# The feed-forward's transposed input is evicted by two engines, the work around the last chunks is dealt out anew, and the last gate products come in halves

## What was changed

The odd groups of the h2 transposes are evicted by VectorE (`tensor_scalar`) and the even ones by ScalarE, each with a semaphore of its own. The list of fillers is dealt out anew from chunk 7 to the end of the retention loop: x's last block starts a chunk earlier, the steps of convolutions 12 to 15 are interleaved over chunks 8 to 11, the h2 groups and the output halves of chunks 15 to 17 change places, and output row 11 moves into the list. The orders on the four engines follow. In the third pass of the feed-forward, the gate and up products of the last block are done in two parts of 256 columns each, and the down products of rows 12 and 13 stand between those of the second part. Each row is centered right behind its own statistics; the last row is centered in halves, and the last two are finished in halves at the end.

```diff
-    F[8] = [x(3, 0, 2), x(3, 2, 4), x(3, 4, 6) + ada(7), x(3, 6, 8)]
-    for n, i in ((9, 12), (11, 15)):
-        c = conv(i)
-        F[n] = [[c[0]], [], [c[1]], [c[2]]]
-    c, d = conv(13), conv(14)
-    F[10] = [[c[0]], [c[1]], [c[2], d[0]], [d[1], d[2]]]
+    F[7][3] += x(3, 0, 2)
+    F[8] = [x(3, 2, 4), x(3, 4, 6), x(3, 6, 8) + ada(7), [("c1", 12)]]
+    F[9] = [[("c2", 12)], [("c1", 13)], [("c3", 12)], [("c2", 13)]]
+    F[10] = [[("c1", 14)], [("c3", 13)], [("c2", 14)], [("c1", 15)]]
+    F[11] = [[("c3", 14)], [], [("c2", 15)], [("c3", 15)]]
     for n in (12, 13, 14):
         a, b = out(2 * n - 24), out(2 * n - 23)
         F[n] = [[a[0]], [a[1]], [b[0]], [b[1]]]
     a, b = out(6), out(7)
-    F[15] = [h2(0, 0, 2), h2(0, 2, 3), [a[0]] + h2(0, 3, 4) + [a[1]], h2(0, 4, 5) + [b[0]] + h2(0, 5, 6) + [b[1]]]
-    a, b = out(8), out(9)
-    F[16] = [[a[0]], [a[1]] + h2(0, 6, 8), [b[0], b[1]] + h2(1, 0, 2), h2(1, 2, 4)]
-    F[17] = [h2(1, 4, 5), h2(1, 5, 8), out(10), []]
+    F[15] = [h2(0, 0, 2), h2(0, 2, 4), [a[0]], [a[1]] + h2(0, 4, 5) + [b[0]] + h2(0, 5, 6) + [b[1]]]
+    a, b, c, d = out(8), out(9), out(10), out(11)
+    F[16] = [[a[0]], h2(0, 6, 7) + [a[1]] + h2(0, 7, 8), [b[0]], [b[1]] + h2(1, 0, 1)]
+    F[17] = [h2(1, 1, 2) + [c[0]] + h2(1, 2, 3), [c[1]] + h2(1, 3, 5), h2(1, 5, 6) + [d[0]] + h2(1, 6, 8) + [d[1]], []]
...
+        P.append(("out", 12 + fi))
+    extra = {3: [("out", 15), ("h2", 2, 0)], 4: [("h2", 2, 1), ("h2", 2, 2)], 5: [("h2", 2, 3), ("norm", 15)],
...
-    for fi in range(7):
-        P.append(("gu", k, len(loads) - 7 + fi, 2, fi, 3))
-        k += 1
-        if fi % 2 == 0:
-            P.append(("dn", 2, 8 + fi // 2))
-    P.extend(("dn", 2, n) for n in range(12, 16))
+    for part in (1, 2):
+        for fi in range(7):
+            P.append(("gu", k, len(loads) - 7 + fi, 2, fi, 3, part))
+            k += 1
+            if part == 1 and fi % 2 == 0:
+                P.append(("dn", 2, 8 + fi // 2))
+            if part == 2 and fi in (2, 5):
+                P.append(("dn", 2, 12 + fi // 3))
+    P.extend(("dn", 2, n) for n in range(14, 16))
     return P, loads
+
+
+PART = {0: slice(0, 512), 1: slice(0, 256), 2: slice(256, 512)}
...
+        a_done = {(gi, b, t): max(k for k in range(len(GU)) if GU[k][1] == gi and GU[k][3] == b and PART[GU[k][4]].start <= 128 * t) + 1
+                  for gi in range(3) for b in range(4) for t in range(4)}
...
-                    e.wait_ge(s["act_h2"], it[1] + 1)
+                    e.wait_ge(s[("act_h2", "dve_h2")[it[1] % 2]], it[1] // 2 + 1)
...
             def gate_up(k):
-                li, gi, fi, b = GU[k]
-                w, pb = wslot(li), 2 * (k % 2)
+                li, gi, fi, b, part = GU[k]
+                w, pb, cs = wslot(li), 2 * (k % 2), PART[part]
+                ncol = cs.stop - cs.start
                 e.wait_ge(d_wgu[w], wcount(li))
                 if gi == 0:
-                    e.wait_ge(s["act_h2"], 8 * (b + 1))
+                    e.wait_ge(s["act_h2"], 4 * (b + 1))
+                    e.wait_ge(s["dve_h2"], 4 * (b + 1))
                 if k == 1:
                     e.wait_ge(s["act_sg"], NT)
                 if k >= 2:
                     e.wait_ge(s["dve_a"], k - 1)
                 for gu in range(2):
                     for kc in range(8):
-                        ins = e.matmul(ps[pb + gu], lhsT=wgu[w][:, gu, kc, :], rhs=h2T[b][:, kc, :], start=(kc == 0), stop=(kc == 7))
+                        ins = e.matmul(ps[pb + gu][:, 0:ncol], lhsT=wgu[w][:, gu, kc, :], rhs=h2T[b][:, kc, cs],
+                                       start=(kc == 0), stop=(kc == 7))
                     ins.then_inc(s["pe_gu"], 1)
...
-                    h2_evac(it[1], ring(it))
+                    if it[1] % 2 == 0:
+                        h2_evac(it[1], ring(it))
...
+            def h2_evac(g, bk):
+                tb, dc = divmod(g, 8)
+                e.wait_ge(s["dve_m2"], 2)
+                e.wait_ge(s["pe_h2"], g + 1)
+                e.tensor_scalar(out=h2T[tb][:, dc, :], in0=ps[bk], scalar1=mod2[:, dc:dc + 1], scalar2=mod2[:, 8 + dc:9 + dc],
+                                op0=ALU.mult, op1=ALU.add).then_inc(s["dve_h2"], 1)
...
             def glu(k):
-                li, gi, fi, b = GU[k]
+                li, gi, fi, b, part = GU[k]
+                cs = PART[part]
+                ncol = cs.stop - cs.start
                 e.wait_ge(s["pe_gu"], 2 * k + 2)
                 e.wait_ge(s["act_si"], k + 1)
-                e.tensor_tensor(out=aT[:, b, fi, :], in0=ps[2 * (k % 2) + 1], in1=sgate[k % 4], op=ALU.mult).then_inc(s["dve_a"], 1)
-
+                e.tensor_tensor(out=aT[:, b, fi, cs], in0=ps[2 * (k % 2) + 1][:, 0:ncol], in1=sgate[k % 4][:, 0:ncol],
+                                op=ALU.mult).then_inc(s["dve_a"], 1)
...
-            def finish_x2(n):
-
+            def center_half(n, half):
+                hs = slice(half * 512, (half + 1) * 512)
                 e.wait_ge(s["dve_mv2"], n + 1)
+                e.wait_ge(d_out[n % 4], 16 * (n // 4))
+                e.scalar_tensor_tensor(out=xn3[n % 4][:, hs], in0=R[n][:, hs], scalar=l2[n % 2]["mv"][:, 0:1], in1=lng[:, hs],
+                                       op0=ALU.subtract, op1=ALU.mult).then_inc(s["dve_lng2"], 1)
+
+            def finish_half(n, half):
+                hs = slice(half * 512, (half + 1) * 512)
+                xh = xn3[n % 4][:, hs]
                 e.wait_ge(s["pl_rstd2"], n + 1)
-                e.wait_ge(d_out[n % 4], 16 * (n // 4))
-                for half in range(2):
-                    hs = slice(half * 512, (half + 1) * 512)
-                    xh = xn3[n % 4][:, hs]
-                    e.scalar_tensor_tensor(out=xh, in0=R[n][:, hs], scalar=l2[n % 2]["mv"][:, 0:1], in1=lng[:, hs], op0=ALU.subtract,
-                                           op1=ALU.mult).then_inc(s["dve_lng2"], 1)
-                    e.wait_ge(s["dve_lng2"], NT - 2 + 2 * (n - NT + 2) + half + 1)
-                    e.scalar_tensor_tensor(out=xh, in0=xh, scalar=l2[n % 2]["rstd"][:, 0:1], in1=lnb[:, hs],
-                                           op0=ALU.mult, op1=ALU.add).then_inc(s["dve_last"], 1)
+                e.wait_ge(s["dve_lng2"], n + 1 if n < NT - 1 else NT + half)
+                e.scalar_tensor_tensor(out=xh, in0=xh, scalar=l2[n % 2]["rstd"][:, 0:1], in1=lnb[:, hs],
+                                       op0=ALU.mult, op1=ALU.add).then_inc(s["dve_last"], 1)
 
             for p in P[3:]:
                 if p[0] == "gu":
@@ -1090,18 +1130,23 @@
                     shift_row(p[1], l1[p[1] % 2], s["pl_rstd1"], s["dve_nmr1"])
                 elif p[0] == "aff":
                     affine_x1(p[1])
+                elif p[0] == "h2":
+                    h2_evac(8 * p[1] + 2 * p[2] + 1, pair(p) + 1)
                 elif p[0] == "dn":
                     n = p[2]
                     down_add(p[1], n, pair(p))
                     if p[1] == 2:
-                        if 1 <= n < NT - 1:
-                            center_x2(n - 1)
                         e.wait_ge(s["dve_dn"], 2 * NT * 2 + 2 * n + 2)
                         if n >= 2:
                             e.wait_ge(s["pl_ve2"], n - 1)
                         stats(R[n], l2[n % 2], s["dve_bn2"], s["dve_mv2"], n)
-            finish_x2(NT - 2)
-            finish_x2(NT - 1)
+                        if n < NT - 1:
+                            center_x2(n)
+            center_half(NT - 1, 0)
+            center_half(NT - 1, 1)
+            for n in (NT - 2, NT - 1):
+                for half in range(2):
+                    finish_half(n, half)
...
-                    if 2 <= n:
-                        affine_x2(n - 2)
                     rstd_row(n, l2[n % 2], s["dve_mv2"], s["pl_ve2"], s["pl_rstd2"], s["act_x2"])
+                    if 1 <= n < NT - 1:
+                        affine_x2(n - 1)
```

More of the change, by code:

```diff
@@ L104, in gu @@
         nonlocal k
-        P.append(("gu", k, len(loads) - 1 if li is None else li, gi, fi, b))
+        P.append(("gu", k, len(loads) - 1 if li is None else li, gi, fi, b, 0))
         k += 1
@@ L114, in ffn_order @@
         P.append(("aff", fi))
-        P.append(("out", 11 + fi))
-    extra = {3: [("out", 14), ("h2", 2, 0)], 4: [("out", 15), ("h2", 2, 1)], 5: [("h2", 2, 2), ("h2", 2, 3), ("norm", 15)],
+        P.append(("out", 12 + fi))
+    extra = {3: [("out", 15), ("h2", 2, 0)], 4: [("h2", 2, 1), ("h2", 2, 2)], 5: [("h2", 2, 3), ("norm", 15)],
              6: [("h2", 3, 0), ("h2", 3, 1)], 7: [("h2", 3, 2), ("h2", 3, 3)]}
@@ L300, in build @@
         "dve_z dve_mod dve_h dve_ada dve_m2 dve_rb dve_u dve_pm dve_yv dve_yc dve_bn dve_mv dve_u32a "
-        "dve_res dve_bn1 dve_mv1 dve_nmr1 dve_lng dve_lnb dve_a dve_dn dve_bn2 dve_mv2 dve_lng2 dve_last "
+        "dve_res dve_bn1 dve_mv1 dve_nmr1 dve_lng dve_lnb dve_a dve_dn dve_bn2 dve_mv2 dve_lng2 dve_last dve_h2 "
```

(82 more changed lines are left out.)

## The computation

```python
h = x * (1.0 + scale_m) + shift_m                 # shift, scale and gates come from c
z = h @ w_in                                      # 3584 columns: conv c, x, b and q, k, v, g
y_conv = bg * conv3(cg * xin)
r = head_groupnorm(retention(rotary(q), rotary(k) * 128 ** -0.5, v))   # chunks of 128 rows, 4 heads
mix = concat([y_conv, silu(g) * r]) @ w_out
x = layernorm(ALPHA * x + gate_m * mix)
h = x * (1.0 + scale_f) + shift_f
ff = (silu(h @ w_gate) * (h @ w_up)) @ w_down     # 2816 hidden columns
x = layernorm(ALPHA * x + gate_f * ff)
```

## Baseline

| what | value |
|---|---|
| median of three executions | 871.29 us |
| the profiled execution, its time | 870.04 us |
| the profiled execution, span of its slowest core | 868.5 us |
| spans of the eight cores | 864.0 to 868.5 us |
| TensorE busy (matmuls) | 781.8 us, 90% |
| VectorE busy | 452.1 us, 52% |
| GpSimd busy | 313.9 us, 36% |
| ScalarE busy | 220.2 us, 25% |
| TensorE's share of the chain that ended last | 78% |
| granted TensorE clock, mean of this core | 0.972 |

### One profiled run, no edit

One profiled execution on the slowest core, in us unless ns is written; L12 is line 12 of the kernel. 1 busy time (PEld: TensorE's weight loads), 2 busy tenths in 40 slices (PEclk: granted clock), 3 DMA queues, 4 the chain that ended last, 5 costly groups with the idle time before them and its releaser, 6 DMA issues.

```text
span 868.5 us, 12638 instructions; the slowest of 8 cores (864.0 to 868.5 us)
## 1 busy us (share of the span) xinstructions
PE 781.8 (90%) x4168; PEld 385.4 (44%) x4248; DVE 452.1 (52%) x740; ACT 220.2 (25%) x384; POOL 313.9 (36%) x333
## 2 busy tenths in 40 slices
PE   0388999999989998899999999999999999999982
PEld 0334445445445444544554444444444444444440
DVE  0046455766466773557558854321124422279778
ACT  1021354435522453622541100011110011112221
POOL 4002235763734573222336610123320036455434
PEclk9689999999999999999999999999999999999995
DMA  8999998762202390248869940146362039782213
GB/s 172 177 155 210 206 187 165 127 97 51 68 25 74 97 146 26 74 75 120 121 75 149 153 62 1 30 92 97 54 94 24 1 62 151 80 101 95 97 49 121
DMA packets 108958, 85.96 MB, mean 99 GB/s; under 512 B 79712, under 2 KB 95328, under 8 KB 108896
## 3 DMA queue, kind: packets, MB, share of 16 engines
q0 software_dynamic: 94640, 39.33, 40.9%
q1 hardware_dynamic: 14256, 45.83, 15.8%
HBM read 116.08 MB, written 8.39 MB: 143 GB/s over the span
## 4 chain that ended last, share of the span: by engine, by line
PE 78%; DVE 8%; issue 5%; DMA 5%; POOL 2%; ACT 1%; DVEq 0%; another core or an unknown queue 0%; POOLq 0%; ACTq 0%
PE ps L598 34%; PE ps L624 16%; PE ps L358 8%; PE ps L367 6%; DMA arena<-w_in 5%; PE ps L437 5%; PE ps L375 3%; PE ps L444 1%; PE ps L352 1%; DVE arena L972 1%; DVE arena L857 1%; DVE arena L900 1%; PE ps L461 1%; DVE arena L889 1%; DVE arena L888 1%
## 5 line engine op out<-in xcount | busy, mean ns | idle before, releaser
L598 PE MATMUL ps<-arena 128*128 128x512 bf16 x1378 | 305.9, 379 | 2.1 <-ACT arena L704 0.5
L598 PEld LDWEIGHTS ps<-arena 128*128 128x128 bf16 x1408 | 137.7, 98 | 164.8 <-issue 0.5
L624 PE MATMUL ps<-arena 128*128 128x512 bf16 x691 | 155.2, 382 | 2.8 <-DVE arena L1055 2.1
L1017 DVE TENSOR_TENSOR arena<-ps,arena 128x512 bf16<-128x512 f32 x88 | 60.5, 690 | 170.2 <-PE ps L598 158.1
L777 ACT ACTIVATE arena<-ps 128x512 f32<-128x512 f32 x88 | 51.9, 594 | 289.0 <-PE ps L598 289.0
L624 PEld LDWEIGHTS ps<-arena 128*128 128x128 bf16 x704 | 69.2, 98 | 86.7 <-issue 4.8
L358 PE MATMUL ps<-arena 128*128 128x512 bf16 x372 | 88.5, 386 | 14.0 <-DMA arena<-w_in 4.0
L1218 POOL TENSOR_TENSOR arena<-arena 128x1024 bf16<-128x1024 f32 x22 | 52.0, 2365 | 99.3 <-PE ps L624 99.2
L367 PE MATMUL ps<-arena 128*128 128x512 bf16 x370 | 86.7, 383 | 0.8
L1152 POOL DMA_DIRECT2D arena<-w_gate x37 | 34.6, 934 | 131.0 <-PE ps L598 130.8
L437 PE MATMUL ps<-arena 128*128 128x512 bf16 x248 | 59.7, 387 | 5.1 <-DVE arena L915 2.9
(11 more groups left out here) (89 smaller groups left out, 783.2 us busy)
## 6 DMA issues: line engine op xcount, KB each, us to landing
arena<-x SPq DMA_DIRECT2D x32, 512.0 KB, 6.9
arena<-w_down SPq DMA_DIRECT2D x22, 512.0 KB, 4.6
arena<-w_gate POOLq DMA_DIRECT2D x37, 256.0 KB, 4.7
arena<-w_up POOLq DMA_DIRECT2D x37, 256.0 KB, 6.2
arena<-ada_w POOLq DMA_DIRECT2D x8, 1024.0 KB, 13.8
arena<-w_in POOLq DMA_DIRECT2D x7, 1024.0 KB, 65.7
out<-arena SPq DMA_DIRECT2D x14, 512.0 KB, 2.6
arena<-ada_w POOLq DMA_DIRECT2D x2, 2048.0 KB, 31.7
```

What stands on the lines that cost most here:

```text
L598: ins = e.matmul(ps[pb + gu], lhsT=wgu[w][:, gu, kc, :], rhs=h2T[b][:, kc, :], start=(kc == 0), stop=(kc == 7))
L624: ins = e.matmul(ps[pb + half], lhsT=aT[:, tb, fi, t * 128:(t + 1) * 128], rhs=wd_s[:, fi, half * 512:(half + 1) * 512], start=(fi == 0), ...
L1017: e.tensor_tensor(out=aT[:, b, fi, :], in0=ps[2 * (k % 2) + 1], in1=sgate[k % 4], op=ALU.mult).then_inc(s["dve_a"], 1)
```

## A guess before measuring

TensorE was taken to set the pace where the change acts, and VectorE the end behind the last matmuls. 871.3 - 5 - 1 - 9 = 856.3, with a little for new waits 857 us, range 849 to 865.

## Measured

Run time went down by 0.94%.

With the change the kernel takes 862.28 us (median of four executions, 861.72 to 862.99). Against the kernel before, timed beside it, the ratio is 0.9906, with a 95% interval of 0.9893 to 0.9920, so 0.8 to 1.1% faster, 8.2 us by the ratio. Some executions of these kernels take several per cent longer on part of the cores, at a lower granted clock; all times and ratios here are those of the other executions. The profiled execution took 861.72 us, its slowest core 860.1 us.

What follows compares the result with a forecast made beforehand.

Steps and rivals of the forecast that it cites:

- three terms: Savings taken off 871.3 us: 5 us from 320 to 380 us, 1 us from 200 to 280 us, 9 us at the end.
- the spread of the convolutions: From 200 to 280 us, where TensorE idles 7.0 us: dealing out the convolutions anew wins 1 us of the 7.
- output halves behind a projection: From 320 to 380 us: an output's second half behind a projection removes a wait and its slow matmuls, 4.5 us.
- evictions of the transposed rows shared between ScalarE and VectorE: From 320 to 380 us: ScalarE loses half of its sixteen evictions to VectorE; part of the 5 us counted back there.
- The 2.87 us wait for a residual: From 320 to 380 us: an output half waits 2.87 us until VectorE's residual empties its PSUM bank; the new order should remove it.
- VectorE's free time, 26 of 60 us busy: From 320 to 380 us: VectorE, busy for 26.0 of the 60 us, has room for eight evictions.
- The largest term: At the end: VectorE done at 853.4 instead of 866.1, 12.7 us less, of which 9 us were taken.
- without a wait at 847.4: At the end: five rows on TensorE from 832.05, 3.06 us each, would end at 847.4 if nothing waits.
- the forecast's list: VectorE's work behind the last matmul: residual half, statistics, two centerings, four finishing halves; six at 0.75 us, 1.5 for the rest.
- The strongest way to the other side: Half-width gate and up matmuls: 98 ns weight loads not hidden, 224 times, add 22 us, making 878; chance of slower 0.05.

## Looking back

### Why the prediction was right, and where its sum was not

The forecast was 857 us, 849 to 865, and faster; 862.28 us was measured. The direction and the range held. The sum behind it did not: 15 us were expected in three terms, about 9 were measured, and most of them come from a place that the sum gave 1 us. That the total stayed inside the range is luck: a term that was far too small made up for two that were too large.

- The main cause of the outcome is the order of the work in chunks 1 to 11 of the retention loop, on TensorE's list of fillers and on VectorE. With that order put back as it was and all else changed, the kernel took 869.3 us, 0.9996 of the time before, against 0.9906 with the change: it carries 7.8 us. The forecast gave this stretch one term, the spread of the convolutions, and 1 us of the 7 us that TensorE idles from 200 to 280 us. That term was mis-sized: by the traces of the slowest cores the new list wins 4.0 us in chunks 7 to 11. Of the kernel before, one wait of 2.32 us for the convolution's last product is gone there, with 1.7 us of slow matmuls behind it.
- A part of it was not in the sum at all. The change also lets VectorE add a modulation product ahead of the convolution's taps in the same chunk. With this order alone in the kernel before, the time was 866.68 us, 0.9966 of the time before, 3.0 us. The addition takes 0.15 us, but behind the taps it kept a PSUM bank occupied for some 6 us, and TensorE waited 1.05 to 1.06 us for it at the start of chunks 5, 6 and 7. It could have been read from the whole diff (the parts of it shown above don't have it) as a change of order on VectorE, and from the trace as three waits on one pair of lines.
- The forecast counted 5 us back from 320 to 380 us, by output halves behind a projection and by evictions of the transposed rows shared between ScalarE and VectorE. The 2.87 us wait for a residual did go, with the slow matmuls behind it. But the step that weighed the sharing by VectorE's free time, 26 of 60 us busy, failed: an eviction needs VectorE at its moment, not on average. Where the last odd groups come among the feed-forward's products, VectorE is in a row operation that takes 3.65 us, and TensorE waits 2.25 us with slow matmuls behind it. From chunk 15 to the first down product the changed kernel takes 182.1 us, 1.6 more than the kernel before. With all these evictions on ScalarE the kernel took 858.12 us (0.9873), and with only those among the feed-forward's products on ScalarE 858.37 us (0.9875): the sharing that the change is named after costs about 2.9 us, though the intervals just touch (0.9893). In the second of these runs the stretch took 178.1 us, so of the 5 us some 2.4 were there.
- The largest term was 9 us at the end, of 12.7 us by which VectorE was to be done earlier with rows 14 and 15 alone behind the last gate products. It was mis-sized: with the old end put back the kernel took 865.11 us (0.9954), so the new end is worth about 4 us (2 to 7), 1.8 to 2.7 us by the traces of the slowest cores. Two steps failed. The forecast had TensorE reach its last matmul without a wait at 847.4, which is 145.3 us from the third pass's first gate product at 702.11; it took 152.8 (848.32 less 695.53). TensorE waits three times for VectorE's half-width product, 1.09, 1.09 and 2.95 us, each time because that product stands behind the statistics and the centering of a row (the last time row 13); and its last 28 matmuls then take 7.89 us on five of the cores, where they take 6.20 on three. With the last of these products alone ahead of the statistics the kernel took 858.06 us (0.9869), 3.2 us less. And VectorE needs 8.7 us behind the last matmul, not 6: at 4.56 us a row, where TensorE takes 3.1, it still has the centering of row 14 before it, which the forecast's list left out.
- The strongest way to the other side, a 98 ns weight load that doesn't hide behind a half-width matmul, did not come: the timeline after has 32 half-width matmuls in 3.49 us (800.49 less 797.00), 109 ns each, half of the 216 ns of a whole one (32 in 6.91 us). The halves cost time in another way, by the waits for their products: TensorE is through a half-width gate and up product in 1.75 us (half of 3.49), and the 3 us of row work that stand ahead of the product on VectorE no longer fit behind it.

```profile
797.00 3.66 PE L606 MATMUL ps<-arena 128*128 128x256 bf16 x32
...
800.49 3.19 PE L634 MATMUL ps<-arena 128*128 128x512 bf16 x14
```

What stays open: the new list for chunks 7 to 11 was not run without the new order of the additions, so its 4.0 us rest on the traces and on the difference of the two runs (7.8 less 3.0 us). Which of its moves counts most was not taken apart. Nor was the new end: it moves rows 12 and 13, and it also centers each row earlier, which takes 1.29 us where it took 3.31; which of the two carries the 4 us was not run. Nor were the other two half-width products, behind which TensorE waits 1.09 us each, moved ahead of the row work.

### What to carry to other kernels

Where PSUM banks go round a ring, read for each evicting engine what stands ahead of the eviction in its list: a 0.15 us operation behind 4 us of other work holds a bank as long as a large one, and moving it costs nothing. Share evictions with another engine only where that engine is free at the moment the bank is full; its mean busy share doesn't tell. When the work behind a last product is reordered, put the operation that releases the matmul engine ahead of the statistics of the row before it.

### What the runs showed of the hardware

VectorE's operations on two SBUF inputs stretched when GpSimd ran at the same time. In the kernel before, around 237 us:

```profile
237.23 2.60 POOL L1176 TENSOR_TENSOR arena<-arena 128x1024 bf16<-128x1024 f32 x1 [0.16 <-issue]
...
237.55 2.30 DVE L859 TENSOR_TENSOR arena<-arena 128x2 f32<-128x2 f32 x1
...
241.45 2.60 PE L358 MATMUL ps<-arena 128*128 128x512 bf16 x8 [2.32 <-DVE arena L868]
243.85 4.63 PE L367 MATMUL ps<-arena 128*128 128x512 bf16 x16
```

The addition of two columns takes 0.15 us elsewhere and here 2.30, until GpSimd's operation is over; the convolution's last product came late by that, and it is what the 2.32 us wait of TensorE hung on. The next 24 matmuls took 1.7 us more than on a core without slow matmuls (2.60 and 4.63 instead of 1.89 and 3.62). The Trainium skill, page "SBUF — State Buffer", section "SBUF: two separate sides", says that the two engines lock a shared pair of ports for a whole instruction, with two-input operations of VectorE among those concerned, and that the one that starts first gets it. The trace agrees here, where GpSimd starts first (2.30 us). At 436.54 us in the kernel after it shows the lock (3.65 instead of 1.22 us) but not the order: by the profile VectorE's operation on a row starts 0.20 us ahead of GpSimd's, and it is the one that is held. The centering of a row at the end shows the same lengthening, in the kernel before:

```profile
845.85 2.34 POOL L1222 TENSOR_TENSOR arena<-arena 128x1024 f32<-128x1024 f32 x1
845.96 3.31 DVE L1064 SCALAR_TENSOR_TENSOR arena<-arena 128x1024 f32<-128x1024 f32 x1
```

It took 3.31 us while GpSimd added the bias of another row. In the kernel after it takes 1.29 to 1.30 us, as it is over before GpSimd's addition starts.

The same wait did not cost the same on every core. Around 442 us all eight cores of the changed kernel's profiled execution idle alike, but the granted clock differs (windows of two cores; after the busy times come clock and DMA):

```profile
core 2: us, PE busy (x) PEld busy (x) DVE busy (x) ACT busy (x) POOL busy (x), PEclk, DMA share, GB/s
417.00:452.00 35.00, 32.59 (x169) 17.00 (x171) 23.89 (x23) 9.79 (x14) 11.93 (x11) 1.00 0.72 79
...
core 5: us, PE busy (x) PEld busy (x) DVE busy (x) ACT busy (x) POOL busy (x), PEclk, DMA share, GB/s
417.00:452.00 35.00, 32.75 (x165) 16.85 (x164) 21.88 (x21) 9.22 (x14) 11.80 (x10) 0.95 0.70 71
```

Cores 0 to 3 stayed at 1.00, cores 4 to 7 fell to 0.95; at the lower of its two levels, 1.2 instead of 2.4 GHz, TensorE lost at least 1.3 us there (31 matmuls in 8.41 us, where 32 take 7.07). It is not bound to these cores: with the last product moved on VectorE, cores 0 and 5 alone fell to 0.95 there. A wait of 2 to 3 us should be counted at its length and, on some cores, more.
